# Summing the masked scores of two scan directions on VectorE before the product with the values

## What was changed

VectorE gets two more instructions for each block, each of which adds the masked scores of the second direction to those of the first in place, for two of the four chunks (256 bf16 elements in each of 128 partitions). They stand behind the second masking of the block. TensorE waits for the sums and multiplies them with the values by one matmul a chunk instead of two.

```diff
             def heads_out(t):
                 hd, dG = t // 4, 1 - dF(t // 4)
-                e.wait_ge(S["v_m"], 2 * t + 2)
+                e.wait_ge(S["v_am"], 2 * t + 2)
...
                     e.matmul(o, lhsT=vh[:, c, :], rhs=am[:, x // 2, x % 2, 0, :], start=True, stop=False)
-                    e.matmul(o, lhsT=vh[:, c, :], rhs=am[:, x // 2, x % 2, 1, :], start=False, stop=False)
                     e.matmul(o, lhsT=SpF[:, c, :], rhs=qh[:, 1 - dG, cs], start=False, stop=False)
...
+            def sum_scores(t, p):
+                e.wait_ge(S["v_m"], 2 * t + p + 1)
+                e.tensor_tensor(out=am[:, p, :, 0, :], in0=am[:, p, :, 0, :], in1=am[:, p, :, 1, :], op=ALU.add).then_inc(S["v_am"], 1)
+
...
                 if t >= 0:
                     mask_scores(t, 1)
+                    sum_scores(t, 0)
+                    sum_scores(t, 1)
                 if P1:
                     for k in range(2):
                         e.wait_ge(S["a_ln2"], 2 * n + k + 1)
...
                 if P2:
                     mask_scores(t, 1)
+                    sum_scores(t, 0)
+                    sum_scores(t, 1)
                 scaled(4 * j)
```

More of the change, by code:

```diff
@@ L63, in build @@
             a_sgt a_sgg a_kt a_s0 a_s1 a_ln2 a_q a_hs a_sq a_v a_rF a_rG a_ep a_en a_rl a_rs a_fsq a_fln a_frs
-            v_k v_c1 v_c2 v_t2 v_t3 v_sil v_fin v_UF v_UG v_m v_sc2 v_mr v_sF v_sG v_u v_yt v_ot
+            v_k v_c1 v_c2 v_t2 v_t3 v_sil v_fin v_UF v_UG v_m v_am v_sc2 v_mr v_sF v_sG v_u v_yt v_ot
             g_bb g_q g_yc g_SF g_SG g_y g_acc g_yx""".split()
```

## The computation

```python
def chunk_scan(q, k, v, logf, s0):
    def step(S, inp):
        qc, kc, vc, gc = inp
        bcum = jnp.cumsum(gc, axis=2)
        ...
        attn = jnp.einsum('bhtk,bhsk,bhtsk->bhts', qc, kc, decay)   # masked: s <= t
        o = jnp.einsum('bhts,bhsv->bhtv', attn, vc) + jnp.einsum('bhtk,bhkv->bhtv', qc * jnp.exp(bcum), S)
        ...
def bidir_scan(q, k_f, k_b, v, g_f, g_b, s_f, s_b):
    o_f, sf = chunk_scan(q, k_f, v, g_f, s_f)
    o_b, sb = chunk_scan(flip(q), flip(k_b), flip(v), flip(g_b), s_b)
    return o_f + flip(o_b), sf, sb
```

## Where the time went without the edit

| what | value |
|---|---|
| time, median of 3 runs | 1061.58 us |
| the profiled execution: span of its slowest core | 1059.7 us |
| busy over that span | PE 972.2 us (92%), DVE 674.2 (64%), ACT 583.0 (55%), POOL 405.4 (38%) |
| busy from 600 to 700 us | PE 96.96, DVE 77.92, ACT 68.60, POOL 47.62 us |
| granted TensorE clock from 600 to 700 us | 1.00 of full |
| the chain that ended last | PE 57%, DVE 19%, issue 12%, POOL 5%, DMA 2%, ACT 2% |

### Profiler output for the unedited kernel

How to read it: one execution, slowest core, us unless ns; L and a number is a source line. 1 busy time by engine, 2 the same in 40 slices (tenths; PEclk the granted TensorE clock), 3 DMA queues, 4 the chain that set the end, 5 groups by cost and what they waited for, 6 DMA issues and landing times.

```text
span 1059.7 us, 23051 instructions; the slowest of 8 cores (1056.1 to 1059.7 us)
## 1 busy us (share of the span) xinstructions
PE 972.2 (92%) x7312; PEld 591.9 (56%) x7312; DVE 674.2 (64%) x1184; ACT 583.0 (55%) x953; POOL 405.4 (38%) x549
## 2 busy tenths in 40 slices
PE   6987888888789999999999999999999999899996
PEld 6975666666644545555555555555555555444442
DVE  0025666666655568777787777877878778644443
ACT  2235666663345556766766666666666666422222
POOL 0242122230003236446355454554545546434432
PEclk9988999999989999999999999999999999899999
DMA  8869637630040003204105014022032023613332
GB/s 271 244 100 226 137 97 149 135 81 2 2 125 35 1 1 56 37 1 71 22 1 91 2 20 72 2 43 49 2 51 41 2 41 52 148 57 139 130 153 100
DMA packets 27877, 79.13 MB, mean 75 GB/s; under 512 B 2672, under 2 KB 2672, under 8 KB 26736
## 3 DMA queue, kind: packets, MB, share of 16 engines
q0 software_dynamic: 14800, 29.36, 18.1%
q1 hardware_dynamic: 12960, 48.29, 13.7%
HBM read 98.62 MB, written 8.39 MB: 101 GB/s over the span
## 4 chain that ended last, share of the span: by engine, by line
PE 57%; DVE 19%; issue 12%; POOL 5%; DMA 2%; ACT 2%; DVEq 1%; SPq 0%; POOLq 0%; ACTq 0%
PE pb L610 20%; PE pb L752 10%; PE pb L280 6%; PE pb L720 5%; PE pb L209 5%; DVE s_kh L949 4%; DVE s_W L383 4%; PE pb L202 3%; DVE s_UG L926 3%; DVE s_acc L959 2%; POOL s_qh L1133 2%; DMA s_xt<-x_own 2%; POOL s_SpG L1111 1%; DVE s_acc L962 1%; PE pb L244 1%
## 5 line engine op out<-in xcount | busy, mean ns | idle before, releaser
L610 PE MATMUL pb<-s_hT_own,s_wh 128*128 128x512 bf16 x1024 | 243.6, 382 | 1.2 <-DVE s_cgt L979 0.9
L610 PE MATMUL pb<-s_hT_own,s_wc 128*128 128x512 bf16 x1024 | 238.5, 381 | 2.1 <-DVE s_gate_bc L973 1.8
L610 PEld LDWEIGHTS pb<-s_hT_own,s_wc 128*128 128x128 bf16 x1024 | 96.1, 98 | 113.7 <-issue 15.2
L610 PEld LDWEIGHTS pb<-s_hT_own,s_wh 128*128 128x128 bf16 x1024 | 96.7, 98 | 103.1 <-issue 5.4
L1166 POOL TENSOR_SCALAR s_acc<-s_u,s_convw 128x512 f32<-128x512 f32 x32 | 29.9, 933 | 214.5 <-DVE s_u L1020 214.5
L752 PE MATMUL pb<-s_hT_own,s_ymixT 128*128 128x512 bf16 x384 | 89.7, 383 | 1.9 <-POOL s_ymixT L1123 1.2
L802 ACT ACT_TABLE_LOAD x32 | 41.1, 1283 | 87.2 <-PE pb L610 87.2
L339 ACT ACTIVATE s_W<-pb 128x512 f32<-128x512 f32 (+1 forms) x48 | 25.2, 526 | 77.1 <-DVE s_W L383 42.4
L752 PEld LDWEIGHTS pb<-s_hT_own,s_ymixT 128*128 128x128 bf16 x384 | 38.0, 99 | 49.0 <-issue 4.9
L912 DVE SCALAR_TENSOR_TENSOR s_UF<-s_UF,s_rF,pb 128x128 f32<-128x128 f32 x120 | 41.7, 347 | 35.8 <-POOL s_SpF L1098 19.3
L720 PEld LDWEIGHTS pb<-s_wh,s_hT_own 128*128 128x128 bf16 x1024 | 59.9, 98 | 7.5
(11 more groups left out here) (156 smaller groups left out, 2016.9 us busy)
## 6 DMA issues: line engine op xcount, KB each, us to landing
s_wh<-w_hd POOLq DMA_DIRECT2D x8, 1280.0 KB, 12.7
s_W<-w_ss SPq DMA_DIRECT2D x8, 1024.0 KB, 9.6
s_xt<-x_pre SPq DMA_DIRECT2D x16, 512.0 KB, 12.3
s_xt<-x_own SPq DMA_DIRECT2D x16, 512.0 KB, 7.7
s_wc<-w_cv POOLq DMA_DIRECT2D x8, 1024.0 KB, 10.9
s_wc<-x_own SPq DMA_DIRECT2D x11, 512.0 KB, 3.3
out<-s_wc SPq DMA_DIRECT2D x11, 512.0 KB, 2.7
s_wpa<-w_pa POOLq DMA_DIRECT2D x8, 512.0 KB, 15.8
```

What stands on the lines that cost most here:

```text
L610: mm = e.matmul(bank[:, :], lhsT=w[:, j, :], rhs=hT_own[:, b, j, :], start=(j == 0), stop=(j == KD - 1))
```

## A guess before measuring

Bound taken: each step's path from VectorE's scans over ScalarE to bg and the second sweep's states, with TensorE waiting on it. 1061.6 + 14 (28 x 0.5) - 1 = 1075 us; predicted 1074 us, range 1062 to 1083 us.

## On the chip

The edit hardly moved the run time (+0.42%).

| | before | after |
|---|---|---|
| time, median of 6 runs | 1061.41 us | 1065.59 us |
| ratio to before, 95% interval | | 1.0042 [1.0029, 1.0055] |
| profiled execution, span of its slowest core | 1059.7 us | 1064.4 us |
| busy PE | 972.2 us (92%) | 960.0 us (90%) |
| busy DVE | 674.2 us (64%) | 682.7 us (64%) |

The u product is VectorE's product that empties the bank of cg; it marks the steps of the middle stage. Two of the six runs before and one after took 1142 to 1196 us at a lower granted clock; they are in the medians, and the ratio leaves them out.

The account below looks back on a forecast made before the run.

Parts of the forecast that it names:

- a delay of 0.5 us: VectorE, between second mask and scans: two additions, less some 0.08 us overlap of neighbours, set back the scans about 0.5 us a step.
- the estimate was 0.25 to 0.4 us: Duration of one added VectorE addition, judged from masking 512 elements (0.68 us) and a bf16 copy of 512 (0.354 us).
- the delay goes on through the next gate projections to the states of the second sweep: Behind bg in each middle-stage step: the whole 0.5 us reaches the second sweep's states; 28 steps, 14 us.
- The reading up to the projection bg: Scans, ScalarE's exponentials, squares and value copy, then bg, released just in time: all come later by the whole 0.5 us.
- the four matmuls saved ahead of bg are only spent waiting: TensorE, middle stage: four 128-column matmuls less, 0.24 us a step, bring no gain because bg waits for ScalarE's value copy.
- the estimate was 0.24 us: TensorE time saved a step: four 128-column matmuls at 0.061 us each, some 8 us over 32 steps.
- 1 us back from the matmuls saved there: Last steps, which have no scans: the matmuls saved give back 1 us of the total.
- The way to the other side: ScalarE's chain or the wait on the states swallows the 0.5 us; the 8 us of matmuls stay as gain, 1054 us.

## Review

### Why the prediction had the direction right and the size wrong

**The main cause.** The kernel got slower by 4 to 5 us (1.0042) because the two additions stand ahead of the prefix scans in VectorE's list and set them back by 0.40 us in each of 28 steps. Half of that is paid, and the matmuls saved bring nothing in these steps. With the additions alone, and both products with the values left as they were, the kernel took 1065.04 us (1.0047 [1.0032, 1.0062] of the kernel before, which took 1060.26 us in the same session), within the noise the same as the whole change. With the change the steps went from 18.97 to 19.16 us, and 28 x 0.20 = 5.6 us is what the middle stage lost in the traces (5.7 us).

**The term that was mis-sized.** The prediction took a delay of 0.5 us and carried all of it through to the end of the step, 14 us in all. The delay itself was 0.40 us: an addition lasts 0.284 us (the estimate was 0.25 to 0.4 us) and holds up the next instruction by 0.20 us. One of the two durations behind that estimate was misread: 0.354 us is a mean over two shapes of that copy, of which 512 elements took 0.397 us and 256 elements 0.269 us. The delay of 0.40 us alone would have given 28 x 0.40 - 1 = 10 us, where 4 to 5 us were measured. The step that failed is the last one, "the delay goes on through the next gate projections to the states of the second sweep" as if nothing there had time to spare. It had. The reading up to the projection bg was right: its bank was freed just in time, and bg moved by the whole 0.41 us, and with it ScalarE's table load for the next gates (from 12.34 to 12.75 us in the step). But right behind that load this path meets a second one at ScalarE's sigmoid of g. The sigmoid reuses the memory of the exponentials and waited before the change for GpSimd's query products, 4.8 us in 22 steps, 0.22 us each. So the path over bg had 0.20 to 0.26 us to spare there, and used it up: the sigmoid moved by 0.16 us and the step got longer by 0.19 us. With that one wait shortened in the kernel before, the sigmoid started 0.26 us sooner in the step, and the kernel took 1055.42 us (0.9959 [0.9939, 0.9979]; the kernel before took 1060.65 us in the same session).

**What the delay costs behind the slack.** With every addition of the changed kernel made twice the delay was 0.80 us, steps took 19.55 us and the kernel 1074.52 us (1.0137 [1.0122, 1.0152]): of the first 0.40 us 0.20 is paid, of the second 0.39. The slope of the prediction was that of the second.

**TensorE's saving.** The prediction had it that the four matmuls saved ahead of bg are only spent waiting. In the changed kernel that holds: leaving out four more matmuls of a step there (the states of the first sweep with the queries) left its steps at 19.17 us, and TensorE's wait for ScalarE's squares grew from 8.5 to 14.6 us. In the kernel before, with no addition made, leaving out the four matmuls of the second direction's scores was worth 0.22 us a step (the estimate was 0.24 us): 1053.82 us (0.9939 [0.9923, 0.9956]). So the saving wasn't worthless in itself. It shortens the path over cg, VectorE's keys and GpSimd's query products, which ended last before the change and doesn't any more.

**The last stage.** The forecast was 1 us back from the matmuls saved there. Between cores with the same granted clock the traces show 0.7 to 0.8 us (132.5 to 131.8 us, and 130.9 to 130.1 us, from the end of the middle stage). A core in which 3.4 us there run at half the clock takes another 1.7 us, and the prediction had no term for that: six of the eight cores had it before the change and two after, the slowest core both times.

**The way to the other side.** As the way to a faster kernel the prediction named ScalarE's chain or the wait on the states: if one of them swallowed the delay, 8 us of gain would stay. A slack was there, on ScalarE's chain, but it holds 0.2 of the 0.4 us, and the matmuls that would have been the gain lie on the path beside it. That the result lies inside the stated range of 1062 to 1083 us rests on the width of that range: the amount forecast, 12 to 13 us, was about three times the measured one.

The trace of the kernel before had what was needed: the wait `[0.19 <-POOL s_qh L1133]` at the sigmoid of g. The prediction followed the delay from release to release as far as bg, and not the two steps further where that line stands.

### What to carry to other kernels

Follow a delay from release to release until it comes back to where it started, and at each instruction ask what released it before: where the releaser is on another path, the idle time written there is slack, and the delay loses that much. Where two paths end within a fifth of a microsecond of each other, as here, work moved from one to the other makes the kernel slower by what the longer path grew beyond its slack, and the shorter one gives nothing back. A busy share (TensorE at 97% here) doesn't tell what its work is worth. Moving an instruction to where its engine waits anyway is no sure gain: with the first addition moved up to right behind the first mask the kernel took 1066.38 us (1.0056 [1.0039, 1.0073] of the kernel before). The addition left ahead of the scans now had to wait for the mask right ahead of it, and the scans came as late as before.

### What the runs showed of the hardware

**An addition of bf16.** The in-place addition of 256 bf16 elements lasts 0.284 us, in 64 of them between 0.280 and 0.288. The Trainium skill ("VectorE: DVE Perf Modes", "The perf-mode tier table") has tensor_tensor at two elements a cycle for bf16 in SBUF; the same page gives a fixed term of 151 cycles at 0.96 GHz for an fp32 tensor_tensor ("The TRN2 errata"). An estimate from both is (151 + 128) / 0.96 = 291 ns, and the trace agrees within 7 ns.

**A neighbour's output.** VectorE starts an addition 0.61 us behind the start of a mask of 0.68 us if the addition doesn't read that mask's output, and 0.79 us behind if it waits for it. The Trainium skill ("VectorE: DVE Perf Modes", "Rules for kernel authors") advises to minimize the number of operations and not of semaphores. Here a wait on the neighbour's output costs 0.18 us, almost the 0.20 us of a further addition, and by this measurement it counts.

**VectorE behind GpSimd.** With the first addition moved up to right behind the first mask, it ran beside a product of GpSimd (two inputs in SBUF) and took 0.65 us in place of 0.28: it started at 656.69 us and ended at 657.34 us, 0.15 us after the product had ended at 657.19 us. In 31 of 32 blocks it overlapped with an instruction of GpSimd with two inputs, and each time it ended 0.14 to 0.16 us behind that one. In the last stage, where that one takes 2.3 us, the addition took 1.85 us. By the Trainium skill ("SBUF — State Buffer", "SBUF: two separate sides") VectorE with two inputs in SBUF and a GpSimd instruction that reads SBUF take turns at a shared pair of ports, an instruction at a time; the trace agrees.
